# Six gate blocks from seven products, and smaller pieces for the weight sums

## The edit

Column block pair jp = 0 (8 tiles) stays. Pairs 1 to 3 become six steps of 2 column blocks by 2 token blocks. In a step each gate's four 128 x 512 results come from seven products of 4 matmuls; `at` and `po` of a tile follow as before, now as `gm`. VectorE makes the sums of the gates' weights (`gate_sums`) and of `uT` (`u_sum`, 128 x 2048 each) and adds banks between the products; ScalarE copies banks. The sums of the first MLP weights are made in 16 half-size pieces through four buffers, at new places. The loads of `w_out`, of the rows of h, of the norm gains and of the first MLP weights move too.

```diff
@@ constants
-NPREP = 8
-PREP_AT = (7, 8, 12, 13, 17, 18, 22, 23)
+NPREP = 16
+GATE_PARTS = {"11": (0, 0), "12": (1, 0), "21": (0, 1), "22": (1, 1)}
+GATE_ORDER = (("p1", "M11", "W11", "a", True), ("x", "S3", "T3", "d", True), ("v", "S2", "T2", "b", False),
+              ("p2", "M12", "W21", "a", False), ("u", "S1", "T1", "b", False), "11", ("y", "M22", "T4", "d", False),
+              "22", ("w", "S4", "W22", "b", False), "21", "12")
+GATE_STEPS = 6
+
+PREP_AT = {("it", 2): (0, 1), ("it", 3): (2, 3), (0, "v"): (4, 5), (0, "21"): (6, 7), (1, "21"): (8, 9), (2, "v"): (10,),
+           (2, "12"): (11, 12), (3, "21"): (13,), (4, "v"): (14, 15)}
+PREP_BUF = (0, 1, 2, 3, 0, 1, 2, 3, 0, 1, 2, 0, 1, 2, 0, 1)
@@ TensorE
-            for j in range(8):
+            for j in range(2):
...
+            for n in range(GATE_STEPS):
+                jp, Tp = 1 + n // 2, n % 2
+                for item in GATE_ORDER:
+                    if isinstance(item, str):
+                        c, t = GATE_PARTS[item]
+                        j, T = 2 * jp + c, 2 * Tp + t
+                        es_, ts = slice(j * 128, (j + 1) * 128), slice(T * 512, (T + 1) * 512)
+                        dense(pe, ("gm", n, item, 0), [(wat[:, kc, es_], aT[:, kc, ts]) for kc in range(2)])
+                        dense(pe, ("gm", n, item, 1), [(Wc[:, m, es_], pooled[:, m, ts]) for m in range(6)])
+                        continue
+                    name, mp, wp, _, opens = item
...
+                    if name == "x":
+                        if jp == 1:
+                            pe.wait_ge(usum_done, 7 + Tp)
+                        if Tp == 0:
+                            pe.wait_ge(gsum_done, 8 * jp)
+                    for x in range(2):
+                        key = ("gq", n, name, x)
+                        if name == "p2":
+                            emptied(pe, [("gput_b", n, x)])
+                        if name == "u":
+                            emptied(pe, [("gput_d", n, x)])
+                        o = claim(pe, key)[:, 0:512]
+                        for kc in range(4):
+                            inst = pe.matmul(o, lhsT=WG[jp, x][wp][:, kc, :], rhs=UP[Tp][mp][:, kc, :],
+                                             start=opens and kc == 0, stop=kc == 3, skip_group_check=True)
+                        inst.then_inc(ps_full[at[key][0]], 1)
@@ VectorE
+            def u_sum(Tp, name):
+
+                n = 3 * Tp + ("S1", "S2", "S4").index(name) if name != "S3" else 6 + Tp
+                out, in0, in1, op = {"S1": ("S1", "M21", "M22", ALU.add), "S2": ("S2", "S1", "M11", ALU.subtract),
+                                     "S4": ("S4", "M12", "S2", ALU.subtract), "S3": ("S3", "M11", "M21", ALU.subtract)}[name]
+                if name in ("S2", "S4"):
+                    dve.wait_ge(usum_done, n)
+                dve.tensor_tensor(out=UP[Tp][out], in0=UP[Tp][in0], in1=UP[Tp][in1], op=op).then_inc(usum_done, 1)
+
+            def gate_sums(jp):
+
+                for x, gate in enumerate(("ga", "gp")):
+                    n = 8 * (jp - 1) + 4 * x
+                    W11, W12, W21, W22, T1, T2, T4 = (WG[jp, x][name] for name in ("W11", "W12", "W21", "W22", "T1", "T2", "T4"))
+                    loaded(dve, "%s%d" % (gate, jp))
+                    dve.tensor_tensor(out=T1, in0=W12, in1=W11, op=ALU.subtract).then_inc(gsum_done, 1)
+                    dve.wait_ge(gsum_done, n + 1)
+                    dve.tensor_tensor(out=T2, in0=W22, in1=T1, op=ALU.subtract).then_inc(gsum_done, 1)
+                    dve.tensor_tensor(out=W12, in0=W22, in1=W12, op=ALU.subtract).then_inc(gsum_done, 1)
+                    dve.wait_ge(gsum_done, n + 2)
+                    dve.tensor_tensor(out=T4, in0=W21, in1=T2, op=ALU.subtract).then_inc(gsum_done, 1)
+
-            for it in range(32):
+            for it in range(8):
                 j, T = divmod(it, 4)
...
-                if it in PREP_AT:
-                    prep_sums(PREP_AT.index(it))
+                for n in PREP_AT.get(("it", it), ()):
+                    prep_sums(n)
+                if it == 2:
+                    gate_sums(1)
+                if it == 4:
+                    full(dve, ("pool", 5, 3))
+                    u_sum(0, "S1")
+                    u_sum(0, "S2")
+                elif it == 5:
+                    u_sum(0, "S4")
+                    u_sum(1, "S1")
+                elif it == 6:
+                    u_sum(1, "S2")
+                elif it == 7:
+                    u_sum(1, "S4")
+                    u_sum(0, "S3")
+                    u_sum(1, "S3")
...
+            for n in range(GATE_STEPS):
+                def extras(place):
+                    for piece in PREP_AT.get((n, place), ()):
+                        prep_sums(piece)
+                    if place == "v" and n in (1, 3):
+                        gate_sums(2 + n // 2)
+
+                for x in range(2):
+                    key = ("gput_d", n, x)
+                    emptied(dve, [("gq", n, "x", x)])
+                    dve.tensor_tensor(out=claim(dve, key)[:, 0:512], in0=w512(full(dve, ("gq", n, "v", x))), in1=GS[6 + x],
+                                      op=ALU.add).then_inc(ps_done[at[key][0]], 1)
+                extras("v")
+                for x in range(2):
+                    key = ("gq", n, "u", x)
+                    dve.tensor_tensor(out=GS[6 + x], in0=w512(full(dve, key)), in1=GS[6 + x], op=ALU.add).then_inc(ps_done[at[key][0]], 1)
+                for part in ("11", "22", "21", "12"):
+                    gated(n, part)
+                    extras(part)
@@ GpSimd queue
                 if W_ORDER[i] == "gp2":
-                    prep_load(0)
-                    prep_load(1)
+                    for n in range(8):
+                        prep_load(n)
                 if W_ORDER[i] == "gp3":
-                    for n in range(2, 6):
+                    for n in range(8, 11):
                         prep_load(n)
                 weights(i)
-                if W_ORDER[i] == "gp0":
-                    pool.wait_ge(at_done, 16)
-                    pool.dma_start(out=wo, in_=w_out_v).then_inc(wo_in, 16)
-
-            for n in range(6, NPREP):
+            for n in range(11, NPREP):
                 prep_load(n)
+            w1b_load(0)
+            for b in range(4):
+                pool.wait_ge(prep_kept[b], 16 * PREP_BUF.count(b))
+            pool.dma_start(out=wo, in_=w_out_v).then_inc(wo_in, 16)
...
-            full(pool, ("gp", 5, 3))
-            full(pool, ("ga", 5, 3))
+            pool.wait_ge(hb_done, 4)
             w1_load(0)
-            full(pool, ("po", 7, 3))
-            for i in range(2):
-                pool.wait_ge(prep_kept[i], 16 * (NPREP // 2))
             w1_sums_load(0)
@@ SyncE
+            full(sp, ("gq", 3, "w", 1))
+            for s in range(3):
+                load_h(s)
+            full(sp, ("gm", GATE_STEPS - 1, "12", 1))
             sp.wait_ge(merged_done, 32)
+            sp.dma_start(out=gmlp_b, in_=gmlp_d).then_inc(gmlp_in, 16)
+            for s in range(3, 7):
+                load_h(s)
```

More of the change, by code:

```diff
@@ L78, with gate_banks, prep_use @@
 LAST_CHUNK = (1, NCH - 1)
-NPREP = 8
-PREP_AT = (7, 8, 12, 13, 17, 18, 22, 23)
+NPREP = 16
+def gate_banks(n):
+    return {"a": ((0, 1), (2, 3))[n % 2], "e": ((2, 3), (0, 1))[n % 2], "d": (4, 5), "b": (6, 7)}
+GATE_PARTS = {"11": (0, 0), "12": (1, 0), "21": (0, 1), "22": (1, 1)}
+GATE_ORDER = (("p1", "M11", "W11", "a", True), ("x", "S3", "T3", "d", True), ("v", "S2", "T2", "b", False),
+              ("p2", "M12", "W21", "a", False), ("u", "S1", "T1", "b", False), "11", ("y", "M22", "T4", "d", False),
+              "22", ("w", "S4", "W22", "b", False), "21", "12")
+MAP_BANKS = {"11": "e", "22": "a", "21": "e", "12": "a"}
+GATE_STEPS = 6
+PREP_AT = {("it", 2): (0, 1), ("it", 3): (2, 3), (0, "v"): (4, 5), (0, "21"): (6, 7), (1, "21"): (8, 9), (2, "v"): (10,),
+           (2, "12"): (11, 12), (3, "21"): (13,), (4, "v"): (14, 15)}
+PREP_BUF = (0, 1, 2, 3, 0, 1, 2, 3, 0, 1, 2, 0, 1, 2, 0, 1)
+def prep_use(n):
+    return PREP_BUF[:n + 1].count(PREP_BUF[n])
 class Banks:
@@ L207 @@
 W_LAST["po0"], W_LAST["po2"] = ("wc", 1, 1), ("wc", 4, 1)
-for jp in range(4):
-    W_LAST["ga%d" % jp], W_LAST["gp%d" % jp] = ("ga", 2 * jp + 1, 3), ("gp", 2 * jp + 1, 3)
+W_LAST["ga0"], W_LAST["gp0"] = ("ga", 1, 3), ("gp", 1, 3)
+for jp in range(1, 4):
+    W_LAST["ga%d" % jp], W_LAST["gp%d" % jp] = ("gq", 2 * jp - 1, "w", 0), ("gq", 2 * jp - 1, "w", 1)
 def score_tiles(gi):
@@ L300, in plan_banks @@
                 B.take((what, j, T), ALLB, "act" if what in ("ga", "gp") else "dve")
+    for n in range(GATE_STEPS):
+        bank = gate_banks(n)
+        for item in GATE_ORDER:
+            for x in range(2):
+                if isinstance(item, str):
+                    B.fill(("gm", n, item, x), bank[MAP_BANKS[item]][x], "dve")
+                    continue
+                name = item[0]
+                if name == "v":
```

(133 more changed lines are left out.)

3 lines of the change are left out of this document (1 added, 2 removed).

## The program it belongs to

```python
u = _rmsnorm(h, norm_mix_g[l])
z = jnp.einsum('bsd,dn->bsn', u, w_in[l])
q, k, v, pz, ga, gp = jnp.split(z, offs, axis=-1)
a = _attention_branch(q, k, v).astype(dt)
p = _pool_branch(pz, w_pool_grp[l], pool_scale[l]).astype(dt)
merged = (jax.nn.sigmoid(ga) * jnp.einsum('bsc,cd->bsd', a, w_att_out[l])
          + jax.nn.sigmoid(gp) * jnp.einsum('bsc,cd->bsd', p, w_pool_out[l]))
h = h + jnp.einsum('bsd,de->bse', merged, w_out[l])
m = _rmsnorm(h, norm_mlp_g[l])
hid = jnp.square(jax.nn.relu(jnp.einsum('bsd,df->bsf', m, w_mlp_in[l])))
h = h + jnp.einsum('bsf,fd->bsd', hid, w_mlp_out[l])
```

## The kernel as it stood

| what | value |
|---|---|
| median of three runs (lowest, highest) | 937.57 us (937.27, 937.77) |
| the profiled execution, its time and its span | 937.42 us, 935.8 us |
| PE (TensorE matmul) busy | 898.7 us, 96% |
| DVE (VectorE) busy | 645.7 us, 69% |
| ACT (ScalarE) busy | 430.2 us, 46% |
| granted TensorE clock, all cores | 0.997 to 0.999 |
| PE share of the chain that ended last | 89% |

### Profiler output for the unedited kernel

How to read it: one execution, slowest core, us unless ns; L and a number is a source line. 1 busy time by engine, 2 the same in 40 slices (tenths; PEclk the granted TensorE clock), 3 DMA queues, 4 the chain that set the end, 5 groups by cost and what they waited for, 6 DMA issues and landing times.

```text
span 935.8 us, 16674 instructions; the slowest of 8 cores (934.7 to 935.8 us)
## 1 busy us (share of the span) xinstructions
PE 898.7 (96%) x5162; PEld 480.8 (51%) x5162; DVE 645.7 (69%) x901; ACT 430.2 (46%) x779; POOL 77.3 (8%) x115
## 2 busy tenths in 40 slices
PE   2899999999999999999999999999999999999996
PEld 1457868476877544444444444444444444444443
DVE  4797145588688646564557869695959796888857
ACT  4686257645577522222223362525343484434253
POOL 2121020100200111101000000000000000000000
PEclk9999999999999999999999999999999999999999
DMA  8984322220604598899849577575756666595914
GB/s 239 324 249 68 46 49 44 49 38 2 68 17 64 80 180 177 174 156 158 236 134 277 95 113 158 91 158 91 156 92 140 109 121 127 102 227 87 238 47 158
DMA packets 47941, 120.20 MB, mean 128 GB/s; under 512 B 22896, under 2 KB 22896, under 8 KB 41712
## 3 DMA queue, kind: packets, MB, share of 16 engines
q0 software_dynamic: 19328, 69.83, 45.0%
q1 hardware_dynamic: 28528, 49.29, 16.8%
HBM read 151.20 MB, written 16.78 MB: 179 GB/s over the span
## 4 chain that ended last, share of the span: by engine, by line
PE 89%; ACT 3%; issue 3%; DVE 2%; DMA 2%; DVEq 0%; SPq 0%; ACTq 0%; POOLq 0%
PE psf L533 23%; PE psf L788 20%; PE psf L841 18%; PE psf L577 8%; PE psf L581 6%; PE psf L588 3%; PE psf L798 3%; PE psf L611 1%; PE psf L659 1%; DMA arena<-w_in 1%; DMA arena<-xh 1%; PE psf L725 1%; ACT arena L912 1%; PE psf L653 1%; PE psf L673 1%
## 5 line engine op out<-in xcount | busy, mean ns | idle before, releaser
L533 PE MATMUL psf<-arena 128*128 128x512 bf16 x1024 | 221.7, 379 | 0.0
L788 PE MATMUL psf<-arena 128*128 128x512 bf16 x896 | 194.8, 379 | 0.7 <-ACT psf L1029 0.7
L841 PE MATMUL psf<-arena 128*128 128x512 bf16 x784 | 170.4, 379 | 0.0
L533 PEld LDWEIGHTS psf<-arena 128*128 128x128 bf16 x1024 | 100.0, 98 | 119.9
L788 PEld LDWEIGHTS psf<-arena 128*128 128x128 bf16 x896 | 87.5, 98 | 106.8 <-issue 1.6
L1304 DVE SCALAR_TENSOR_TENSOR arena<-psf,arena 128x512 f32<-128x512 f32 x184 | 128.5, 746 | 9.7 <-PE psf L798 5.8
L841 PEld LDWEIGHTS psf<-arena 128*128 128x128 bf16 x784 | 76.7, 98 | 92.5
L577 PE MATMUL psf<-arena 128*128 128x512 bf16 (+1 forms) x480 | 113.8, 378 | 4.3 <-DMA arena<-w_in 3.7
L1029 ACT ACTIVATE psf<-psf 128x512 f32<-128x512 f32 x60 | 33.3, 592 | 138.2 <-PE psf L788 93.8
L1270 DVE TENSOR_TENSOR arena<-psf,arena 128x512 f32<-128x512 f32 x64 | 44.0, 691 | 73.1 <-PE psf L533 73.1
L1018 ACT ACTIVATE arena<-psf 128x512 f32<-128x512 f32 x64 | 38.1, 597 | 118.4 <-PE psf L533 118.4
(11 more groups left out here) (109 smaller groups left out, 916.4 us busy)
## 6 DMA issues: line engine op xcount, KB each, us to landing
arena<-xh SPq DMA_DIRECT2D x48, 512.0 KB, 10.3
arena<-w_m POOLq DMA_DIRECT2D x24, 1024.0 KB, 10.3
arena<-w1t POOLq DMA_DIRECT2D x8, 2048.0 KB, 18.6
arena<-w_in POOLq DMA_DIRECT2D x20, 512.0 KB, 10.1
arena<-w_m POOLq DMA_DIRECT2D x16, 512.0 KB, 12.6
w1t<-arena SPq DMA_DIRECT2D x8, 1024.0 KB, 6.6
y<-arena SPq DMA_DIRECT2D x15, 512.0 KB, 3.3
arena<-w_m POOLq DMA_DIRECT2D x16, 256.0 KB, 15.0
```

What stands on the lines that cost most here:

```text
L533: inst = pe.matmul(o, lhsT=l, rhs=r, start=i == 0, stop=i == len(pairs) - 1)
L788: inst = pe.matmul(o, lhsT=w1_part(wp, kc, 2 * g + x), rhs=MP[ps][mp][:, kc, :], start=opens and kc == 0, stop=kc == 3, skip_group_check=True)
L841: inst = pe.matmul(o, lhsT=HP[hp][:, f, q * 128:(q + 1) * 128], rhs=WP[wp][:, f, :], start=opens and f == 0, stop=f == 3, skip_group_check ...
```

## A guess before measuring

It took TensorE, running back to back at 0.216 us per matmul, to bound the changed gate stage. Its terms, -10.4 + 5 + 2.4, gave about -3 us; with a little lost it predicted 935.2 us, range 930.5 to 941.5.

## Timing with the edit

Change in run time: +1.3%.

| what | before | after |
|---|---|---|
| median of the runs | 937.6 us | 949.87 us (948.79 to 951.49) |
| ratio to before, 95% interval | | 1.0133 (1.0115 to 1.0150) |
| the profiled execution, time and span of its slowest core | 937.42, 935.8 us | 949.93, 947.8 us |
| spans of the eight cores | 934.7 to 935.8 us | 938.9 to 947.8 us |
| VectorE busy | 645.7 us | 679.4 us |

The account below looks back on a forecast made before the run.

Parts of the forecast that it names:

- The matmuls saved, 10.4 us: Gate stage: six steps use 7 products of 4 matmuls in place of 8, 96 become 88 per step, saving 10.4 us.
- Sums ahead of the casts, "about 5 us": Fourth tile: 16 VectorE operations, some 7 us, precede the casts of its pooled maps, so TensorE waits about 5 us.
- Sums of uT, "2.4 us" of waiting in the first step: Eight sums of 1.22 us fill tiles four to seven, ending about 2.4 us after the first step's second product wants them.
- With a little lost to the late norm gain and the fuller queues: After the sum of about -3 us: a small unpriced loss from the late norm gain and fuller queues, forecast 935.2 us.
- The way to slower that it named: Output projection's weights land late, h rows and first MLP weights crowding queues; 10 us waiting gives about 944 us; slower 0.25.

## Review

### Why the prediction was wrong

The prediction was 935.2 us, within 930.5 to 941.5; the measured time is 949.9 us, ratio 1.0133 (1.0115 to 1.0150).

**The main cause of the slower time** is a transfer that the prediction did not count as a cost: the change starts the first MLP chunk's weights (1024 and 2048 KB) after the fourth of 16 tiles of h in the output projection, in the middle of the DMA transposes that bring each tile, scaled, to the MLP as its input m. Before, they were issued at 439.5 and 482.8 us, ahead of the first transpose. One transpose then took 19.7 us from issue to landing (3.0 to 8.6 before), and VectorE stood 13.5 us for its buffer, one of three. VectorE can make up less than 1 us per tile of 3.46 us, so its lag ran on through ScalarE's squares (for the norm) into the MLP's first copies: TensorE idle for 2.5 and 6.8 us, with the clock down after the second, 11.5 us in all. With those 3 MB cut to a sliver the kernel took 937.9 us (1.0003). With the 1024 KB alone cut out it took 948.8 us, and with the 2048 KB also moved ahead of the transposes, and the norm gain early, 939.2 us. The Trainium skill, "DMA: Bandwidth & Descriptors", section "Issuing engines are not separate DMA queues", says that DMAs started by different engines end up on the same 16 DMA engines and interleave there; these runs agree, as GpSimd's load held up SyncE's transposes by 10 us and more.

**The matmuls saved, 10.4 us: right.** The last five of the six steps of seven products took 19.0 us each for 88 matmuls, 0.216 us apiece, with no wait. With those 3 MB, the first 16 weight sums and the sums of uT all cut to slivers the kernel took 928.5 us, 9.1 under before.

**Sums ahead of the casts, "about 5 us": the place right, the price low.** VectorE made 16 sums for the weights ahead of the casts that the fourth tile needs. (The prediction calls two of their pieces quarter-size; at 512 columns in place of 1024 they are half-size.) They took 6.2 us, 0.42 us each, where it had some 7, and ended at 338.1. TensorE stopped after 16 matmuls, not 18, and was idle for 3.3 us; its full stream began again at 340.3, 4.0 us late in place of 5. But then it ran at half its clock for a stretch, so that the fourth tile and those after it cost 6.5 us. The windows show it (busy time of each engine, then the granted clock, DMA share and GB/s); a clock of 0.50 is 1.2 GHz of the 2.4:

```profile
342.00:345.00 3.00, 3.00 (x9) 1.07 (x8) 1.72 (x3) 0.00 (x0) 2.08 (x4) 0.50 0.79 69
...
348.00:352.00 4.00, 4.00 (x20) 1.84 (x19) 3.09 (x5) 1.02 (x2) 0.00 (x0) 1.00 1.08 319
```

With those sums cut short the idle time and the low clock went together, and the stretch fell by 6.1 us. The Trainium skill, "TensorE: Matmul & The Clock Gate", in "Part 1: The HAM clock gate", says that this clock has two states, 1.2 and 2.4 GHz, and that it is activity that holds it at the higher; the 0.50 and 1.00 here agree.

**Sums of uT, "2.4 us" of waiting in the first step: right as idle time (2.50), low as a cost (4.3),** again for the clock. Here the low clock is not certain: with the sums ahead of the casts cut short, the same 2.50 us cost 2.7. For both terms together the prediction had 7.4 and the trace 10.8 (6.5 + 4.3).

**"With a little lost to the late norm gain and the fuller queues": this step failed.** The norm gain (the factors that VectorE scales h with) was little, as said: with it loaded early the kernel still took 949.4 us. The fuller queues were 11.5 us, against the 0.6 that lies between its sum (937.6 less 3.0) and the 935.2. It is not the share of bandwidth that tells: from 500 to 520 us the DMA share was 1.08 before, 1.12 after and 1.13 with the 3 MB cut out. What differs is what the load stands in front of.

**The way to slower that it named** was late projection weights, or the rows of h and the first MLP weights crowding the queues, at 944 us. The projection weights landed in 18.3 us from 459.4, at 477.7, and were first needed at 483.1, so they cost nothing. The crowding was the true one, but it stood in half a sentence, priced at 10 us of waiting with no transpose named, and outside the sum. It should have been a term of the sum, with the transposes, three buffers deep, as what it hits.

The delay is not special to transposes: a plain load of 512 KB of h, issued on SyncE's queue at 504.3, landed in 18.6 us too. How the DMA engines share their time so that small transfers wait as long as the large one is not shown by these runs.

### What to carry to other kernels

When a change moves a large load, list the small transfers with few buffers that run where it lands, and price the load as a delay of one of those by its full landing time (here 19.7 us beside a load of 18.8), not as a share of bandwidth. Work put on an engine that "has room" must be placed behind, not ahead of, what the bounding engine waits for next; and a wait of a few us of TensorE can cost up to twice its length through the clock (3.3 us of idle time cost 6.5 here). When a saving has vanished, cut out all suspected costs in one kernel: if that closes the account, the saving is real and the rest is placing.

### What the runs showed of the hardware

- Idle times of TensorE of 3.3 and 6.8 us in a stream of full matmuls were followed by a few us at a granted clock of 0.50. One of 2.50 us was followed by a low clock in one kernel and not in another (4.3 against 2.7 us for the same step), nor on every core of one run. One of 2.47 us, in the projection, was not: the 80 matmuls behind it ran at 0.216 us each.
- The longest landing of a DMA transpose between two SBUF places went from 8.6 us (median 3.7) to 19.7 (median 5.5) when 3 MB of loads from another engine's queue were issued beside it; on all eight cores, from 6.4 to 8.7 us to 16.6 to 20.9.
- A plain load of 512 KB issued 2 us behind those 3 MB landed in 18.6 us.
- The same 2048 KB landed in 12.2 us ahead of the transposes and in 18.8 us among them.
